# Input projection of a hybrid decoder step: S5 pieces earlier in the order, split products from tile 8

### Which function is being tuned?

```
h = rmsnorm(x, norm_mix)
z = h @ w_in                      # 1024 x 3352, split into 13 groups
qkv = causal_conv_silu([d_q d_k d_v])        # 9 groups of 128 columns
q, k = l2norm per head of 64      # the first 6 of these 9 groups
beta, alpha, i, f  = gates        # row vectors with cumulative sums and maxima
ys = s5_ssm(s_u, ...)             # complex diagonal scan over 256 channels
zg = gelu(ys); s5_out = zg * sigmoid(zg @ w_glu + b_glu)
```

### What does the change do?

Three edits in the stage of the input projection; nothing behind it changes.

1. U1 moves to `qkv[:, 0:2]`, which holds the roots of the norm until h is done; ScalarE's `u1` now waits for all 24 parts of h. With that, `u1` no longer has to follow `bt`, and all S5 pieces move to earlier blocks: `u1` starts after block (2,1), where it was (3,2), the S rounds after (4,1) to (5,0), where they were (5,1) to (6,0), the Y rounds after (5,1) and (5,2), and the last pieces after (7,1), where they were (9,2). `y1s` on ScalarE gets a wait for the end of the S rounds.
2. The rows pieces change places: `R` 0 moves from (3,0) to (4,0), `R` 1 from (4,0), ahead of the first S round, to (4,1), behind it, `R` 2 stays at (5,0), `R` 3 at (6,0), `R` 4 moves from (7,0) to (8,0), `R` 5 stays at (9,0).
3. `FIRST_SPLIT` goes from 11 to 8: tiles 8, 9 and 10 (c1, l10, c2) become split products; `HI` moves to (6,1), (6,2), (7,0) and `LO` to the three blocks of tile 7, in place of tile 10.

```diff
-        U1 = regA[:, 0:2048].rearrange("p (g i n) -> p g i n", g=16, i=LC)
+        U1 = qkv[:, 0:2, :].rearrange("p n t -> p (n t)")[:, 0:2048].rearrange("p (g i n) -> p g i n", g=16, i=LC)
...
-        FIRST_SPLIT = 11
+        FIRST_SPLIT = 8
...
-        fills = [("bt", k) for k in range(4)] + [("u1", k) for k in range(4)] + [("u1s", k) for k in range(2)] + \
-                [("u2", k) for k in range(4)] + [("u2s", 0), ("kf", 0), ("kf", 1)] + \
+        fills = [("u1", k) for k in range(4)] + [("u1s", k) for k in range(2)] + [("u2", k) for k in range(4)] + \
+                [("bt", k) for k in range(4)] + [("u2s", 0), ("kf", 0), ("kf", 1)] + \
...
-        after = {(3, 0): [("R", 0)], (3, 1): [("bt", 0), ("bt", 1)], (3, 2): [("bt", 2), ("bt", 3), ("u1", 0)],
-                 (4, 0): [("u1", 1), ("u1", 2), ("u1", 3), ("R", 1)], (4, 1): [("u1s", 0), ("u1s", 1), ("u2", 0)], (4, 2): [("u2", 1), ("u2", 2), ("u2", 3)],
-                 (5, 0): [("u2s", 0), ("kf", 0), ("kf", 1), ("R", 2)], (5, 1): [("S", 0, 0), ("S", 0, 1)], (5, 2): [("S", 1, 0), ("S", 1, 1)],
-                 (6, 0): [("S", 2, 0), ("S", 2, 1), ("R", 3)],
-                 (7, 0): [("Y", 0, 0), ("Y", 0, 1), ("R", 4)], (7, 1): [("Y", 1, 0), ("Y", 1, 1)], (7, 2): [("Y", 2, 0), ("Y", 2, 1)],
-                 (8, 0): [("y1", 0), ("y1", 1)], (8, 1): [("y1", 2), ("y1", 3)], (8, 2): [("y1s", 0), ("y1s", 1)],
-                 (9, 0): [("yo", 0), ("yo", 1), ("R", 5)], (9, 1): [("yo", 2)], (9, 2): [("yo", 3), ("yos", 0)],
+        after = {(2, 1): [("u1", 0), ("u1", 1)], (2, 2): [("u1", 2), ("u1", 3), ("u1s", 0)],
+                 (3, 0): [("u1s", 1), ("u2", 0), ("u2", 1)], (3, 1): [("u2", 2), ("u2", 3), ("bt", 0)],
+                 (3, 2): [("bt", 1), ("bt", 2), ("bt", 3)],
+                 (4, 0): [("u2s", 0), ("kf", 0), ("kf", 1), ("R", 0)], (4, 1): [("S", 0, 0), ("S", 0, 1), ("R", 1)], (4, 2): [("S", 1, 0), ("S", 1, 1)],
+                 (5, 0): [("S", 2, 0), ("S", 2, 1), ("R", 2)], (5, 1): [("Y", 0, 0), ("Y", 0, 1)],
+                 (5, 2): [("Y", 1, 0), ("Y", 1, 1), ("Y", 2, 0), ("Y", 2, 1)],
+                 (6, 0): [("y1", 0), ("y1", 1), ("y1", 2), ("R", 3)], (6, 1): [("y1", 3), ("y1s", 0), ("y1s", 1)],
+                 (6, 2): [("yo", 0), ("yo", 1)], (7, 0): [("yo", 2)],
+                 (7, 1): [("yo", 3), ("yos", 0)], (8, 0): [("R", 4)], (9, 0): [("R", 5)],
...
-        for b, at_ in enumerate(((9, 1), (9, 2), (10, 0))):
+        for b, at_ in enumerate(((FIRST_SPLIT - 2, 1), (FIRST_SPLIT - 2, 2), (FIRST_SPLIT - 1, 0))):
             then(*at_, "HI", b)
-            then(10, b, "LO", b)
+            then(FIRST_SPLIT - 1, b, "LO", b)
...
                 def u1(q):
+                    act.wait_ge(sem("h_ready"), NB * KT)
...
                 def y1s(q):
+                    act.wait_ge(sem("hend_ready"), 1 + len(ROUND))
```

### What did one profiled run look like?

One profiled execution on the slowest core, in us unless ns is written; L12 is line 12 of the kernel. 1 busy time (PEld: TensorE's weight loads), 2 busy tenths in 40 slices (PEclk: granted clock), 3 DMA queues, 4 the chain that ended last, 5 costly groups with the idle time before them and its releaser, 6 DMA issues.

```text
span 1614.6 us, 34641 instructions
## 1 busy us (share of the span) xinstructions
PE 1564.3 (97%) x14790; PEld 1420.8 (88%) x14790; DVE 1133.2 (70%) x1750; ACT 673.6 (42%) x1170; POOL 218.6 (14%) x198
## 2 busy tenths in 40 slices
PE   8999999999999998999999999999999999999996
PEld 6676678999898996599986689999999999999995
DVE  8947577652377758646533698986788678877889
ACT  3452654421344433312344454635463446344632
POOL 2020122334133321523000210000000000000000
PEclk9999999999999999999999999999999999999998
DMA  5110011112333216401051103030303030302003
GB/s 183 40 41 27 26 41 38 40 41 63 61 58 73 47 32 244 154 14 53 27 228 60 53 1 105 1 105 1 105 1 105 2 105 1 98 9 91 15 1 108
DMA packets 53288, 100.77 MB, mean 62 GB/s; under 512 B 7856, under 2 KB 34848, under 8 KB 52880
## 3 DMA queue, kind: packets, MB, share of 16 engines
q1 hardware_dynamic: 52032, 96.25, 19.0%
q0 software_dynamic: 1104, 2.32, 0.5%
HBM read 90.38 MB, written 7.58 MB: 61 GB/s over the span
## 4 chain that ended last, share of the span: by engine, by line
PE 56%; DVE 4%; ACT 1%; issue 1%; DVEq 0%; ACTq 0%
PE ps L2250 13%; PE ps L2252 13%; PE ps L2251 13%; PE ps L2084 4%; PE ps L2092 3%; PE ps L2090 3%; PE ps L2091 3%; PE ps L2164 1%; PE ps L2055 1%; PE ps L2125 1%; DVE regA L2921 1%; PE ps L2064 1%; DVE froot L2915 0%; DVE acc L2598 0%; PE ps L2152 0%
## 5 line engine op out<-in xcount | busy, mean ns | idle before, releaser
L2250 PE MATMUL ps<-v_hi,o_hi 128*128 128x264 f32 x1792 | 510.7, 285 | 3.1 <-issue 3.1
L2251 PE MATMUL ps<-v_lo,o_hi 128*128 128x264 f32 x1792 | 508.9, 284 | 0.0
L2252 PE MATMUL ps<-v_hi,o_lo 128*128 128x264 f32 x1792 | 508.7, 284 | 0.0
L2250 PEld LDWEIGHTS ps<-v_hi,o_hi 128*128 128x128 f32 x1792 | 336.8, 188 | 3.6 <-issue 3.3
L2252 PEld LDWEIGHTS ps<-v_hi,o_lo 128*128 128x128 f32 x1792 | 337.4, 188 | 0.0
L2251 PEld LDWEIGHTS ps<-v_lo,o_hi 128*128 128x128 f32 x1792 | 337.1, 188 | 0.3
L480 PE MATMUL ps<-regH,regW 128*128 128x352 f32 x432 | 131.8, 461 | 0.0
L472 PE MATMUL ps<-regA_ra,more_ra 128*128 128x352 f32 x384 | 126.9, 330 | 0.2 <-DVE regH_ra L1020 0.2
L474 PE MATMUL ps<-regA_ra,regW_ra 128*128 128x352 f32 x384 | 123.3, 321 | 0.0
L473 PE MATMUL ps<-regH_ra,more_ra 128*128 128x352 f32 x384 | 123.2, 321 | 0.0
L480 PEld LDWEIGHTS ps<-regH,regW 128*128 128x128 f32 x432 | 80.9, 190 | 43.7 <-issue 0.8
(11 more groups left out here) (507 smaller groups left out, 3138.7 us busy)
## 6 DMA issues: line engine op xcount, KB each, us to landing
raw<-w_ff_in SPq DMA_DIRECT2D x32, 512.0 KB, 3.7
regW<-w_in_in SPq DMA_DIRECT2D x27, 512.0 KB, 3.5
regW<-w_ff_in SPq DMA_DIRECT2D x24, 512.0 KB, 4.4
regA<-xT_in SPq DMA_DIRECT2D x6, 1408.0 KB, 16.2
regA<-scr SPq DMA_DIRECT2D x48, 96.0 KB, 3.6
feat<-cv_in SPq DMA_DIRECT2D x8, 512.0 KB, 14.6
regH<-ck_in SPq DMA_DIRECT2D x8, 512.0 KB, 8.4
ext<-w_ff_in SPq DMA_DIRECT2D x8, 512.0 KB, 4.8
```

What stands on the lines that cost most here:

```text
L2250: pe.matmul(bank, hi, x_hi, start=begins, stop=False, skip_group_check=over)
L2251: pe.matmul(bank, hi, x_lo, start=False, stop=False, skip_group_check=over)
L2252: ins = pe.matmul(bank, lo, x_hi, start=False, stop=(k == 3), skip_group_check=over)
```

### How fast was the old version?

| what | value |
|---|---|
| runs | 1615.31, 1617.97, 1614.06 us; median 1615.31 |
| profiled execution | 1616.42 us, span 1614.6 us |
| TensorE matmul busy | 1564.3 us (97% of the span) |
| VectorE busy | 1133.2 us (70%) |
| ScalarE busy | 673.6 us (42%) |
| GpSimd busy | 218.6 us (14%) |

### What was predicted before the run?

TensorE's own work was taken to bound the stage. Split -8.2, LS 2 and LS 3 -5.9, bt -0.8, S(2,1) +4.7, LS 1 +16.5, LS 3 +1.0, clock +2.5 made +9.8 us: 1625 us, range 1613 to 1630.

### Did it help?

The edit cost 0.85% of the run time.

The changed kernel takes 1631.24 us (median of 4 runs, 1627.82 to 1631.57) beside 1614.68 us of the kernel before; the ratio is 1.0085, 95% interval 1.0065 to 1.0105. It is slower, as forecast. 1625 was forecast; the median lies 1.2 us above the upper end of the range. The profiled execution took 1631.57 us with a span of 1629.7 us, 15.1 us more than before.

The account below looks back on a forecast made before the run.

Parts of the forecast that it names:

- Split products: Nine blocks of tiles 8 to 10 moved out as split blocks: 8.2 us of TensorE time saved.
- S(2,1): New TensorE wait near 105 us for a bank VectorE frees late, R 1 standing between S rounds: +4.7 us.
- VectorE's queue: VectorE's ordered work from yo 0 to CV 1, slowed by GpSimd, makes TensorE wait before LS 1: +16.5 us.
- LS 2 and LS 3: TensorE's old waits at these head sums go, -5.9 us; a wait at LS 3 costs +1.0 us.
- The clock: TensorE's clock falls to its lower level: +2.5 us after the LS 1 wait, 0 after the S(2,1) wait.
- The sum: All terms together for the changed kernel: +9.8 us, giving 1625 us.
- priced at nothing: U1's new home, bt behind u1, HI, and the lead of DMAs and weight loads over their use: 0 us.
- VectorE free of GpSimd, clock kept: Rival: LS 1 waits 10.5 us, no clock loss; +0.8 us, 1616 us; chance 0.22.
- full lock, two clock losses: Rival: both GpSimd pairs delay VectorE in full, clock falls after S(2,1) too; +18.5 us, 1634 us; chance 0.08.
- the queue keeps pace: Rival: VectorE does not run out of time between yo 0 and CV 1; -10 us, 1605 us; chance 0.10.

Follow-up runs that it names:

- both moves: The changed kernel with R 0 after block (3,2), R 1 after (4,0) and R 4 after (6,0); 1612.51 us, ratio 0.9949 to the kernel before.

### Why was the prediction right, and where it fell short?

- *Split products, 8.2 us saved.* Held, as nearly as one execution of each tells: 9.4 us between the two kernels that differ in FIRST_SPLIT alone, 8.9 without the waits and the start of tile 2.
- *S(2,1), +4.7 us.* Held: 4.44 us, released by the adds of VectorE, with R 1 from 101.85 to 107.7 us as walked.
- *VectorE's queue, +16.5 us.* Held: 16.46 us. The queue took 55.0 us (158.19 to 213.24), walked as 55.3. CV 0 was delayed by 3.5 us as assumed, R 4 by 6.3 us for an assumed 6.0, and the plain lengths were 0.5 us shorter than walked. That the wait came out to the tenth is in part luck. The 6.0 was a choice between 0 and 12.2, made of 3.5 us beside the first pair of halves and 2.5 beside the second; the rows give 2.5 and 3.8. And the queue began 3.2 us later than walked (158.19 for 155.0) while TensorE came 3.1 us later (199.2 for 196.1), so that the two errors cancelled.
- *LS 2 and LS 3.* LS 2's wait went, LS 3's fell to 1.51 us; 1.0 had been taken.
- *The clock, +2.5 us at one wait, 0 at the other.* This is the term that was mis-sized. It fell in both waits and cost 4.8 us in all. Behind LS 1 the loss was 2.6 us, as taken; the error is the 0 at S(2,1). There S(2,1) and block (5,1) lost 2.7 us (8.17 us from 110.04 to 118.21, 5.45 with TensorE kept busy), of which 2.2 us show at LS 1 in the comparison with that kernel, whose queue took 0.5 us longer. This loss also explains most of the arrival at LS 1 at 199.2 us in place of 196.1. The prediction had bounds of 0 to 3.4 us there and chose the lower one without a row for it.
- *The sum.* +9.8 us was forecast, 12.5 us arose in the stage: 2.3 from the clock, 0.5 from LS 3, 0.25 from a later start of tile 2 (41.97 us for 41.72), less 0.3 at S(2,1). The sum closes to within about half a microsecond, so what was priced at nothing (U1's new home, bt behind u1, HI, the covers) cost no more than that together. The 2.6 us behind the stage were not forecast and are of the size by which that part differs from run to run; what sets them is open.
- *The rival "VectorE free of GpSimd, clock kept".* Neither condition held, as the kernels with GpSimd kept away (6.3 us) and with TensorE kept busy (4.8 us) show.
- *The rival "full lock, two clock losses".* Half of it came. The clock fell twice, but GpSimd's second 6.2 us did not come; with the 2.6 us behind the stage the span was 15.1 us longer, between the forecast's 9.8 and this rival's 18.5. Two operations of R 4 were held up for the rest of a GpSimd instruction (the last section), yet the sum was 6.3 us and not near 12.2. That bound was made of GpSimd's times beside CV 2, 6.1 us a pair, where an undisturbed pair takes 4.3 us (200.46 to 204.78 us in the kernel before), and GpSimd was idle in the middle of R 4, from 194.45 to 199.31 us.
- *The rival "the queue keeps pace".* It is what the kernel with R 4 in the idle stretch shows: its mark lies 6.0 us ahead of the kernel before, with S(2,1)'s wait and its clock still in it, for the rival's 10. With both moves it is 10.7 us, and the written order of two small pieces took more than twice that. The prediction counted that stretch (128 to 155 us; 128 to 158 measured) for this rival, and rightly held that the written order keeps R 4 out of it.

### What carries over to other kernels?

When every engine follows a written order, work that is moved must be summed on the queue of the engine that stands behind the wait, not on the one that is made faster: the whole of what is ahead of the piece that releases the bound engine, with the time at which the queue can start. Look for an idle stretch just ahead of a full one and put the pieces without a deadline there; two such moves turned 0.85% slower into 0.5% faster. A wait of the matmul engine can be dearer than its length, by what the low clock costs in the products behind it: here 1.6 to 2.9 us for the waits of 4.4 us, 2.6 for the one of 16.5.

### What did the runs show of the hardware that was not expected?

- VectorE operations on 6 partitions are held up by GpSimd as those on 128 are: 3.17 and 3.31 us beside it, 1.25 and 1.21 us without. Each of the two ends about one plain length behind the GpSimd instruction that it met: at 195.56 us behind 194.45, at 204.73 behind 203.65. It goes the other way too: R 4's scan, which began at 189.96 us, ahead of GpSimd's instruction at 190.09, kept its 2.27 us, and that instruction took 4.36 us, where the next one of its line took 2.34. The Trainium skill, SBUF — State Buffer, section "Who interferes with whom", calls the port pair that the two engines share an exclusive lock and has a VectorE instruction with two SBUF inputs contend with a GpSimd instruction that reads SBUF; these rows agree.
- The granted clock fell at a wait of only 4.4 us (mean 0.52 from 108.6 to 115.4 us), and the block behind it lost 2.2 us. How long it stayed low was not fixed by the wait: 6.8 us in three kernels with this wait, 3.4 us in the one with R 4 moved alone.
- Shorter waits went either way. Those of 2.22 and 2.95 us in the kernel before, 2.17 and 3.04 us with the new order and whole products, and 2.13 us with R 4 moved alone left the clock at its higher level. One of 2.13 us in the kernel with both moves and one of 2.17 us in the kernel with both moves and whole products were each followed by 3.4 us at the lower one.
